# Up projection: the high weights times both halves of h in one matmul of 512 columns

## The edit

hT_hi and hT_lo become the two halves of one tensor hT, so that 512 columns in a row hold both for each k. Up units 1 to 15 no longer use product(): for each of the two halves i of a unit the low weights go over hT_hi in a run of 256-column matmuls, and the high weights over both halves in one matmul of 512 columns, so that high x high and low x high lie in columns 0 to 255 of a bank and high x low in columns 256 to 511. A unit takes two banks in place of one. ACT copies the second part out of PSUM (in place of the relu), DVE adds the first, and a further DVE instruction computes max(s, 0) x s. x_own moves to another place, where y_hi and y_lo lay, and is therefore loaded only after the second mix unit; the loads of units 9 and up are issued behind it.

```diff
@@ -283,20 +283,21 @@
         probs = place("probs", VALUES, 2048, 2, D)
         cqT_hi = place("cqT_hi", VALUES, 4096, KD, TOK, dtype=F32R)
         cqT_lo = place("cqT_lo", VALUES, 6144, KD, TOK, dtype=F32R)
-        hT_hi = place("hT_hi", SIDE, 7680, KD, TOK, dtype=F32R)
-        hT_lo = place("hT_lo", SIDE, 11776, KD, TOK, dtype=F32R)
+        hT = place("hT", SIDE, 7680, KD, 2 * TOK, dtype=F32R)
+        hT_hi, hT_lo = hT[:, :, :TOK], hT[:, :, TOK:]
         coT_hi, coT_lo = hT_hi, hT_lo
         pT_hi = place("pT_hi", SIDE, 0, KD, TOK, dtype=F32R)
         pT_lo = place("pT_lo", SIDE, 2048, KD, TOK, dtype=F32R)
         gain_cross_post = place("gain_cross_post", SIDE, 6144, D)
         gain_mlp_post = place("gain_mlp_post", KEYS, 2048, D)
-        x_own = place("x_own", SIDE, 9728, 2, D)
+        x_own = place("x_own", SIDE, 11776, 2, D)
         z_mix = place("z_mix", SIDE, 0, 2, D)
         z_own = place("z_own", KEYS, 0, 2, D)
         act_hi = [place(f"act_hi{s}", VALUES, 4096 + 1024 * s, 2, TOK, dtype=F32R) for s in range(4)]
         act_lo = [place(f"act_lo{s}", VALUES, 4096 + 1024 * s + 512, 2, TOK, dtype=F32R) for s in range(4)]
         relu = [place(f"relu{s}", VALUES, BANK * s, BANK) for s in range(2)]
         up_rows = place("up_rows", VALUES, 2048, BANK)
+        up_sum = [place(f"up_sum{s}", VALUES, 2560 + BANK * s, BANK) for s in range(2)]
         squared = [place(f"squared{s}", VALUES, 1024 + BANK * s, BANK) for s in range(2)]
 
         mask_then_gain = sb("mask_then_gain", [P, D])
@@ -377,6 +378,7 @@
         up_rows_mm, up_rows_copied = sem("up_rows_mm"), sem("up_rows_copied")
         relu_done, sq_done, act_hi_done, act_lo_done = (sem("relu_done"), sem("sq_done"), sem("act_hi_done"),
                                                         sem("act_lo_done"))
+        up_summed = sem("up_summed")
         power_done = sem("power_done")
         stored = sem("stored")
 
@@ -401,6 +403,10 @@
         UP_ROWS_BANK = 2
         PT_BANK = ((6, 7), (0, 1))
         COT_BANK = (2, 3, 4, 5)
+
+        def up_banks(n):
+
+            return ps[:, 6:8] if n % 2 else ps[:, 0:2]
 
         def tall_bank(kind, n):
             return ps[:, TALL_BANK[kind][n % 4]]
@@ -518,15 +524,16 @@
 
                 for j in range(5):
                     unit_load(j)
-                sp.wait_ge(scores_mm, TOTAL_CHUNKS)
-                sp.dma_start(x_own, a["own_x"].rearrange("(t p) n -> p t n", p=P)).then_inc(x_own_in, 16)
                 sp.wait_ge(shift_done, len(ROWS))
                 sp.dma_start(gain_mix_post, a["norm_mix_post"].partition_broadcast(P)).then_inc(post_gain_in, 16)
                 for j in range(5, 8):
                     unit_load(j)
                 sp.wait_ge(value_mm, len(VALUE_STEPS))
                 sp.dma_start(gain_cross_post, a["norm_cross_post"].partition_broadcast(P)).then_inc(cross_gain_in, 16)
-                for j in range(8, AT["up", 0]):
+                unit_load(8)
+                sp.wait_ge(step_mm, AT["mix", MIX_ORDER[1]] + 1)
+                sp.dma_start(x_own, a["own_x"].rearrange("(t p) n -> p t n", p=P)).then_inc(x_own_in, 16)
+                for j in range(9, AT["up", 0]):
                     unit_load(j)
                 sp.wait_ge(step_mm, AT["cv", 2] + 1)
                 sp.dma_start(gain_mlp_post, a["norm_mlp_post"].partition_broadcast(P)).then_inc(mlp_gain_in, 16)
@@ -907,7 +914,8 @@
                 cv_high(3)
                 for n in range(4):
                     act.wait_ge(coT_mm, n + 1)
-                    act.activation(coT_hi[:, 2 * n:2 * n + 2], ps[:, COT_BANK[n]], ACT.Copy).then_inc(coT_hi_done, 1)
+                    act.activation(coT_hi[:, 2 * n:2 * n + 2], ps[:, COT_BANK[n]].rearrange("p (d s) -> p d s", d=2),
+                                   ACT.Copy).then_inc(coT_hi_done, 1)
                 split(19)
                 split(20)
                 z_square("co_z", 0, "co", 1, z_own)
@@ -925,7 +933,11 @@
                         act.wait_ge(step_mm, s + 1)
                         if n >= 2:
                             act.wait_ge(sq_done, n - 1)
-                        act.activation(relu[n % 2], tall_bank("up", n), ACT.Relu).then_inc(relu_done, 1)
+                        if n == 0:
+                            act.activation(relu[0], tall_bank("up", 0), ACT.Relu).then_inc(relu_done, 1)
+                        else:
+                            act.activation(relu[n % 2].rearrange("p (d s) -> p d s", d=2), up_banks(n)[:, :, TOK:], ACT.Copy
+                                           ).then_inc(relu_done, 1)
                         act.wait_ge(sq_done, n + 1)
                         if n >= 4:
                             act.wait_ge(step_mm, AT["down", n - 4] + 1)
@@ -1334,7 +1346,15 @@
                         dve.wait_ge(relu_done, n + 1)
                         if n >= 2:
                             dve.wait_ge(act_lo_done, n - 1)
-                        dve.tensor_tensor(squared[n % 2], relu[n % 2], tall_bank("up", n), ALU.mult).then_inc(sq_done, 1)
+                        if n == 0:
+                            dve.tensor_tensor(squared[0], relu[0], tall_bank("up", 0), ALU.mult).then_inc(sq_done, 1)
+                        else:
+                            dve.tensor_tensor(up_sum[n % 2].rearrange("p (d s) -> p d s", d=2),
+                                              relu[n % 2].rearrange("p (d s) -> p d s", d=2), up_banks(n)[:, :, :TOK],
+                                              ALU.add).then_inc(up_summed, 1)
+                            dve.wait_ge(up_summed, n)
+                            dve.scalar_tensor_tensor(squared[n % 2], up_sum[n % 2], 0.0, up_sum[n % 2], ALU.max, ALU.mult
+                                                     ).then_inc(sq_done, 1)
                         dve.wait_ge(act_hi_done, n + 1)
                         dve.tensor_tensor(act_lo[n % 4], squared[n % 2].rearrange("p (d s) -> p d s", d=2),
                                           f32(act_hi[n % 4]), ALU.subtract).then_inc(act_lo_done, 1)
@@ -1704,12 +1724,29 @@
                 transpose_rows(1, 1, count_unit=True)
                 up_rows_of(1).then_inc(up_rows_mm, 1)
 
+                def up(n):
+
+
+                    hi, lo = unit(AT["up", n], KD)
+                    for i in range(2):
+                        cols, bank = slice(i * P, (i + 1) * P), up_banks(n)[:, i]
+                        pe.matmul(bank, hi[:, 0, cols], hT[:, 0], start=True, stop=False)
+                        for k in range(KD):
+                            pe.matmul(bank[:, :TOK], lo[:, k, cols], hT_hi[:, k], start=False, stop=False)
+                        for k in range(1, KD):
+                            if (n, i, k) == (1, 0, KD // 2):
+                                up_rows_transpose()
+                            last = pe.matmul(bank, hi[:, k, cols], hT[:, k], start=False, stop=(k == KD - 1))
+                    last.then_inc(step_mm, 1)
+
                 for s in range(AT["up", 1], len(STEPS) - 2):
                     kind, n = STEPS[s]
                     if kind == "up":
-                        if n >= 4:
-                            pe.wait_ge(sq_done, n - 3)
-                        tall("up", n, hT_hi, hT_lo, {(0, KD // 2): up_rows_transpose} if n == 1 else {})
+                        if n == 2:
+                            pe.wait_ge(sq_done, 1)
+                        elif n > 2:
+                            pe.wait_ge(up_summed, n - 2)
+                        up(n)
                     else:
                         pe.wait_ge(act_lo_done, n + 1)
                         wide("down", n, act_hi[n % 4], act_lo[n % 4], 0, n == 0)
```

## The computation

```python
        mixed = jnp.concatenate([o_attn, o_pool], axis=-1) @ w_out[l]
        x = x + _rmsnorm(mixed, norm_mix_post[l])
        ...
        h = _rmsnorm(x, norm_mlp_pre[l])
        z = jnp.square(jax.nn.relu(h @ w_up[l])) @ w_down[l]
        x = x + _rmsnorm(z, norm_mlp_post[l])
```

## Where the time went without the edit

| what | value |
|---|---|
| time, median of 3 runs | 617.21 us (614.51 to 618.18) |
| profiled execution, span of core 2 | 629.3 us (its own time is that of this slowest core) |
| spans of cores 4 to 7 in it | 609.2 to 613.1 us |
| TensorE (PE) busy | 608.4 us, 97% |
| VectorE busy | 374.0 us, 59% |
| ScalarE busy | 309.6 us, 49% |
| up matmuls, 128x256, each of the three lines x304 (cross queries included) | 86.0 us a line, mean 283 ns |
| down matmuls, 128x512, each of the three lines x128 | 50 us a line, mean 390 ns |
| squared (DVE) / relu (ACT), x16 | mean 687 ns / 597 ns |
| high parts (ACT) / low parts (DVE) of a unit | mean 1914 ns / 2289 ns |
| core 2, 450 to 600 us | PE busy 150.00 us, granted clock 1.00 |
| chain that ended last | PE 89%, DMA 4%, DVE 3% |

### Profiler output for the unedited kernel

One profiled execution on the slowest core, in us unless ns is written; L12 is line 12 of the kernel. 1 busy time (PEld: TensorE's weight loads), 2 busy tenths in 40 slices (PEclk: granted clock), 3 DMA queues, 4 the chain that ended last, 5 costly groups with the idle time before them and its releaser, 6 DMA issues.

```text
span 629.3 us, 8684 instructions; the slowest of 8 cores (608.2 to 629.3 us)
## 1 busy us (share of the span) xinstructions
PE 608.4 (97%) x3496; PEld 537.6 (85%) x3496; DVE 374.0 (59%) x537; ACT 309.6 (49%) x507; POOL 41.7 (7%) x85
## 2 busy tenths in 40 slices
PE   5999999999999999779999999999999999999996
PEld 5788898888888888668888899998989999899994
DVE  3676726545566545789765776664775464554624
ACT  4577612234355434556676484563663543534422
POOL 0003000000010000400000210000000100000001
PEclk8888888888899999989999999999999999999999
DMA  7997305232214312133049647333375556556401
GB/s 187 313 294 226 87 33 154 87 122 72 72 52 132 102 71 68 67 134 134 1 139 292 238 132 272 104 131 133 134 250 190 180 184 214 187 174 226 136 0 67
DMA packets 26455, 91.14 MB, mean 145 GB/s; under 512 B 7952, under 2 KB 8976, under 8 KB 19632
## 3 DMA queue, kind: packets, MB, share of 16 engines
q1 hardware_dynamic: 26416, 90.60, 44.7%
HBM read 89.54 MB, written 1.05 MB: 144 GB/s over the span
## 4 chain that ended last, share of the span: by engine, by line
PE 89%; DMA 4%; DVE 3%; SPq 2%; ACT 1%; issue 0%; DVEq 0%; POOLq 0%; POOL 0%; ACTq 0%
PE banks L153 26%; PE banks L154 26%; PE banks L155 26%; PE banks L1441 3%; DMA raws<-in_stream 2%; PE banks L1421 2%; DMA keys_raw<-in_w_in 2%; PE banks L1422 2%; PE banks L1431 2%; PE banks L1398 1%; SPq L463 1%; DVE mT_lo L1190 1%; PE banks L1567 0%; DVE kst L1000 0%; DVE rotated L984 0%; DVE ring_lo L1198 0%
## 5 line engine op out<-in xcount | busy, mean ns | idle before, releaser
L1198 DVE TENSOR_TENSOR ring_lo<-raws,ring_hi 128x2048 fp32r<-128x2048 f32 x51 | 115.5, 2289 | 37.5 <-ACT ring_hi L725 37.5
L153 PE MATMUL banks<-w_lo,x_hi 128*128 128x512 f32 x256 | 109.5, 428 | 5.6 <-DVE w_lo L948 5.6
L155 PE MATMUL banks<-w_hi,x_lo 128*128 128x512 f32 x256 | 107.0, 418 | 0.0
L154 PE MATMUL banks<-w_hi,x_hi 128*128 128x512 f32 x256 | 106.9, 418 | 0.0
L725 ACT ACTIVATE ring_hi<-raws 128x2048 fp32r<-128x2048 f32 x52 | 97.9, 1914 | 9.7 <-DMA raws<-in_stream 7.6
L153 PE MATMUL banks<-hT_lo,ring_hi 128*128 128x256 f32 x304 | 86.0, 283 | 0.0
L155 PE MATMUL banks<-hT_hi,ring_lo 128*128 128x256 f32 x304 | 86.0, 283 | 0.0
L154 PE MATMUL banks<-hT_hi,ring_hi 128*128 128x256 f32 x304 | 86.0, 283 | 0.0
L153 PEld LDWEIGHTS banks<-w_lo,x_hi 128*128 128x128 f32 x256 | 53.2, 208 | 16.6 <-issue 5.5
L155 PEld LDWEIGHTS banks<-w_hi,x_lo 128*128 128x128 f32 x256 | 53.1, 207 | 11.1
L154 PEld LDWEIGHTS banks<-w_hi,x_hi 128*128 128x128 f32 x256 | 53.3, 208 | 10.0
(11 more groups left out here) (221 smaller groups left out, 1186.4 us busy)
## 6 DMA issues: line engine op xcount, KB each, us to landing
raws<-in_stream SPq DMA_DIRECT2D x52, 1024.0 KB, 6.4
x_raw<-in_xT SPq DMA_DIRECT2D x16, 512.0 KB, 5.0
x_row<-in_x SPq DMA_DIRECT2D x16, 512.0 KB, 5.3
keys_raw<-in_w_in SPq DMA_DIRECT2D x12, 512.0 KB, 11.2
keys_raw<-in_w_in SPq DMA_DIRECT2D x8, 256.0 KB, 9.3
own_raw<-in_own_xT SPq DMA_DIRECT2D x4, 288.0 KB, 13.2
own_rows<-in_own_x SPq DMA_DIRECT2D x1, 1024.0 KB, 10.7
x_row<-in_mem SPq DMA_DIRECT2D x2, 512.0 KB, 4.7
```

What stands on the lines that cost most here:

```text
L153: pe.matmul(out, w_hi, x_lo, start=start, stop=False)
L154: pe.matmul(out, w_hi, x_hi, start=False, stop=False)
L155: return pe.matmul(out, w_lo, x_hi, start=False, stop=stop)
L1198: dve.tensor_tensor(ring_lo[ring_slot(j)], raws[raw_slot(j)], f32(ring_hi[ring_slot(j)]), ALU.subtract).then_inc(ring_lo_done, 1)
```

## Forecast, written ahead of the run

The prediction took TensorE to bound the stretch where the change acts. From 617.2 us it subtracted 2.6 for fewer matmuls and added 0.4 for the later load of own x: 615.0 us, range 611.8 to 618.3.

## Measured

New time over old: 0.9961, so close to no change.

The changed kernel takes 615.72 us (median of 20 runs) against 618.14 us for the kernel before (20 runs beside them). The ratio is 0.9961, with a 95% interval of 0.9944 to 0.9977: 2.4 us less, between 1.4 and 3.5.

The account below looks back on a forecast made before the run.

Parts of the forecast that it names:

- TensorE sets the time in the up and down units: From 450 to 600 us, TensorE was said to be always busy at granted clock 1.00, with ACT and DVE having slack.
- The start-to-start distance: In TensorE's matmuls, the spacing of starts counts, not durations: 0.120 us for 256 columns, 0.227 or 0.232 for 512.
- The size of the saving: In 15 up units, 240 pairs of matmuls become single ones, saving 1.9 to 3.1 us, taken as 2.6.
- The further DVE instruction is hidden: Between up and down units, the new addition of about 0.69 us hides behind a 5.4 us unit, at the last just.
- The late load of own x: After the second mix unit, own x lands at 351.9 us, may delay units 9 and 10; mostly hidden, costs 0.4 us.
- The way to a slower time: Own x and unit loads land in 14 us, normalization misses the transposes by 4 us: 618.6 us; no separate chance given.

## Looking back

### Why the prediction was right

The prediction was 615.0 us, 2.2 less than the 617.2 of before. Measured were 615.72 us against 618.14 us for the kernel before in the same series, a ratio of 0.9961 (0.9944 to 0.9977): 2.4 us less. The kernel before was itself 0.9 us slower in this series than in the three runs that the prediction started from, so the difference is what can be compared.

The main cause of the measured outcome is the number of matmuls. Each one, with the load of its stationary block, takes about 0.013 us beside its columns, and the change makes 240 fewer of them (3,256 in place of 3,496) with the same columns. Each matmul has its own weight load in all these kernels, so the runs do not show which of the two the 0.013 us belongs to. In the MLP the up units (hT times the up weights) and the down units alternate; in an up unit the high weights now go over both halves of hT, high and low, in one matmul of 512 columns and not in two of 256. The stretch from the first to the last down matmul, with 14 of the 15 changed up units in it, fell from 167.3 to 164.6 us on all cores, 224 matmuls fewer. With the 512-column matmuls split into two of 256 again and all else left as changed, it was 167.3 us again and the kernel took 1.000 (0.998 to 1.002) of the time of before. With each 512-column matmul of a down unit split in two instead, and the up units left as changed, 384 more matmuls made the stretch 5.3 us longer than the 164.6.

Point by point:

- TensorE sets the time in the up and down units: right. No wait of TensorE stands in that stretch before or after.
- The start-to-start distance is what counts, 0.120 us for 256 columns and 0.227 to 0.232 for 512, and not the durations of 283 and 390 ns: right, and it decides everything. By the durations the change would have saved 2 x 283 - 390 = 176 ns a pair, 42 us in all.
- The size of the saving, 1.9 to 3.1 us, taken as 2.6: it was 2.7 in 14 units, and with the first unit 2.8 to 2.9. The term was a little too small, since the 0.232 for a wide matmul, from which its lower bound came, was read from six that stood right after narrow ones. In a run of wide ones it is 0.227: 24 take 5.44 us. The seven wide ones behind the narrow run of an up unit average 0.230, which takes a little off; but the up units now end in wide matmuls, and so the down units behind them start at the full pace, 0.03 us a unit.
- The further DVE instruction is hidden, at the last unit only just: right. In the trace after, the low part of the last activation is done at 599.75 + 0.69 = 600.44 us, and the group of matmuls that waits for it starts at 600.89, 0.45 us later and without a wait:

```profile
599.75 0.69 DVE L1359 TENSOR_TENSOR act_lo<-squared,act_hi 128x512 fp32r<-128x512 f32 x1 [0.70 <-ACT act_hi L944]
```

```profile
600.89 0.39 PE L153 MATMUL banks<-ring_lo,act_hi 128*128 128x512 f32 x1
```

- The late load of own x (the core's own rows of x, to which the outputs are added) gives back 0.4 us: right in its mechanism, and not tested in its size. The load landed in 7.2 us on the slowest core of the changed kernel (6.4 was assumed), DVE waited 4.6 us for it, and TensorE lost nothing there. The unit loads behind it held ACT back, as was said. Between its first transposes of own x and the scores of the cross attention TensorE needs 30.5 or 30.6 us; on five of the 40 core records with the late load (five executions of eight cores) it needed 0.3 to 2.2 us more, and with own x loaded early (24 records) it never did. Over all 40 that is 0.1 us on average. But the time is that of the slowest core. By the spans of their cores, none of these five executions would have been more than about 0.3 us shorter without the loss, since another core, which lost 0.3 us or nothing, took as long or longer; how often it is otherwise isn't known. With own x early and the matmuls kept wide the ratio was 0.993 (0.9905 to 0.9955), which overlaps that of the change. So the load costs between nothing and some 2 us in an execution; a closer figure stays open. That the forecast saving of 2.2 us and the measured 2.4 lie so close together does not confirm the 0.4 us, as the measured interval, 1.4 to 3.5 us, is wider than that.
- The way to a slower time, with own x and the loads behind it landing in 14 us and 4 us lost on TensorE, didn't come: own x landed in 4.8 to 7.9 us on the 40 core records, and the worst of them had 2.2 us lost.

The Trainium skill, "TensorE: Matmul & The Clock Gate", section "Back-to-back issue gap", gives N / 2.4 + 2.5 ns for an isolated matmul at the high clock, and says that in a stream of weight loads and matmuls both set the spacing. By the 2.5 ns the change would save 240 x 2.5 ns = 0.6 us, an estimate from that page. The measurement decides. In this kernel, at a granted clock of 1.00, the higher of its two levels (2.4 GHz), 256 more columns take 0.227 - 0.120 = 0.107 us, and 0.120 - 0.107 = 0.013 us of a spacing are left beside the columns; 224 fewer matmuls gave 2.7 us, 0.012 each. Whether the load of the stationary block sets this rest, no run here separates.

### What to carry to other kernels

Where TensorE is busy all the time, read the distance between starts, not the mean duration of a matmul: here two matmuls of 256 columns merged into one of 512 save 0.013 us, 5% of the pair, and not the third that the durations suggest (176 of 566 ns). If two products share a stationary operand, they can be one matmul with the two moving tiles side by side, and they need not lie side by side in memory, as the run with own x between the two halves of hT showed. Look at what has to move to make room: a load that goes later can delay the loads queued behind it, and here it cost single cores up to 2.2 us, nearly what the change brought.

### What the runs showed of the hardware

A matmul of 512 columns starts 0.240 us before the next one when it stands right behind narrow ones (612.38 to 612.62 us on core 2 of the kernel before, 591.38 to 591.62 on core 1), and 0.227 us in a run of wide ones. Mixed one by one, a narrow and a wide one together take 0.348 to 0.353 us against 0.120 + 0.227 = 0.347 us at their own paces. Over the whole stretch the mixed order took 164.6 or 164.7 us and the order in runs 164.5 or 164.6, so reordering brought nothing here. The number of matmuls, 0.013 to 0.014 us each, was nearly the same cost whether the split ones read hT or the weight ring as the moving operand.
